# Depthwise convolution over three engines: GpSimd takes one chunk of channels, TensorE keeps one and a part of another

## What was changed

Chunk 2 goes to GpSimd: one multiply-and-add of the bias for the first tap, and for each of the other 30 a multiply into a scratch tile and an addition, 61 instructions, each of which waits for the one before. VectorE takes chunks 0, 1, 3, 4, 5 and the first 23 taps of chunk 6. TensorE takes chunk 7 and the last 8 taps of chunk 6. The matmuls of the mean take the chunks in another order, and VectorE forms the product of chunk 2 in the middle of a pair of chunks.

```diff
@@ -824,7 +824,8 @@
     TAPS = 31
     W = S + 30
     ND = 16
-    FOR_DVE = 6
+    FOR_DVE = (0, 1, 3, 4, 5, 6)
+    FOR_POOL = 2
     SHARED = 8
     HALF = 15
     fence = False
@@ -837,6 +838,7 @@
         self.diag_used = sem("diag_used")
         self.tap_done = sem("tap_done")
         self.last_done = sem("last_done")
+        self.pool_done = sem("pool_done")
         self.conv_act = sem("conv_act")
         self.mean_ready = sem("mean_ready")
         self.centered = sem("centered")
@@ -860,10 +862,10 @@
     def hid_chunk(self, n):
         return self.hid_done, n + 1
 
-    def convolved(self, c):
-
-
-        return self.HALF + (c + 1) * self.TAPS
+    def convolved(self, n):
+
+
+        return self.HALF + (n + 1) * self.TAPS
 
     def sp(self, sp):
         w = self.k.arg["conv_w_pw1"][0]
@@ -890,8 +892,7 @@
                                                 start=q == 0, stop=q == KC - 1)
                 last.then_inc(k.w_used if m else self.up_ready, 1)
         n = 0
-        for c, taps, bank in ((6, range(self.TAPS), 4), (7, range(self.TAPS), 5),
-                              (5, range(self.TAPS - self.SHARED, self.TAPS), 6)):
+        for c, taps, bank in ((7, range(self.TAPS), 5), (6, range(self.TAPS - self.SHARED, self.TAPS), 6)):
             pe.wait_ge(self.u_ready, c + 1)
             for j in taps:
                 pe.wait_ge(self.diag_ready, n + 1)
@@ -899,14 +900,16 @@
                                         stop=j == self.TAPS - 1).then_inc(self.diag_used, 1)
                 n += 1
 
-        for c in (0, 1, 2, 3, 4, 6, 7, 5):
-            if c < 5:
-                pe.wait_ge(self.tap_done, self.convolved(c))
-            elif c == 5:
+        for c in (0, 1, 3, 4, 7, 2, 5, 6):
+            if c == 6:
                 pe.wait_ge(self.last_done, 1)
+            elif c == 7:
+                pe.wait_ge(self.conv_act, 1)
+            elif c == self.FOR_POOL:
+                pe.wait_ge(self.pool_done, self.TAPS)
             else:
-                pe.wait_ge(self.conv_act, c - 5)
-            last = nc.tensor.matmul(k.bank[:, 0, 0:S], k.c("mean"), k.big[:, c, :], start=c == 0, stop=c == 5)
+                pe.wait_ge(self.tap_done, self.convolved(self.FOR_DVE.index(c)))
+            last = nc.tensor.matmul(k.bank[:, 0, 0:S], k.c("mean"), k.big[:, c, :], start=c == 0, stop=c == 6)
         last.then_inc(self.mean_ready, 1)
         for b in range(4):
             pe.wait_ge(self.squared, b + 1)
@@ -919,9 +922,7 @@
 
         def diags(a, b):
             for n in range(a, b):
-                c, j = 6 + n // self.TAPS, n % self.TAPS
-                if n >= 2 * self.TAPS:
-                    c, j = 5, j + self.TAPS - self.SHARED
+                c, j = (7, n) if n < self.TAPS else (6, n - self.SHARED)
                 if n >= self.ND:
                     act.wait_ge(self.diag_used, n - self.ND + 1)
                 nc.scalar.activation(self.diag(n), k.c("ident"), ACT.Copy,
@@ -937,13 +938,9 @@
                                  bias=k.p("conv_b_pw1", KC + c)).then_inc(self.gate_ready, 1)
             if c == 5:
                 diags(0, self.ND)
-        diags(self.ND, self.TAPS + self.ND)
-        for c in (6, 7):
-            act.wait_ge(self.diag_used, (c - 5) * self.TAPS)
-            nc.scalar.activation(k.big[:, c, :], k.bank[:, c - 2, 0:S], ACT.Identity,
-                                 bias=k.p("conv_b_dw", c)).then_inc(self.conv_act, 1)
-            if c == 6:
-                diags(self.TAPS + self.ND, 2 * self.TAPS + self.SHARED)
+        diags(self.ND, self.TAPS + self.SHARED)
+        act.wait_ge(self.diag_used, self.TAPS)
+        nc.scalar.activation(k.big[:, 7, :], k.bank[:, 5, 0:S], ACT.Identity, bias=k.p("conv_b_dw", 7)).then_inc(self.conv_act, 1)
         chain(nc.scalar.activation(k.ss[:, 0:1], k.c("ones")[:, 0:1], ACT.Sqrt))
         for b in range(4):
             act.wait_ge(self.centered, b + 1)
@@ -980,26 +977,25 @@
             tapped["all"] += 1
             tapped[c] = tapped["all"]
 
-        for c in range(self.FOR_DVE):
-            if c <= 4:
-                unit(c)
-            if c == 4:
-                unit(5)
-                unit(6)
+        first = {0: (0,), 1: (1,), 2: (3,), 3: (4,), 4: (5, 6), 5: ()}
+        inside = {1: 2, 4: 7}
+        for n, chunk in enumerate(self.FOR_DVE):
+            for m in first[n]:
+                unit(m)
             for j in range(self.HALF + 1):
-                if c:
-                    tap(c - 1, self.HALF + j)
+                if n:
+                    tap(self.FOR_DVE[n - 1], self.HALF + j)
                 if j < self.HALF:
-                    tap(c, j)
-                if c == 4 and j == 8:
-                    unit(7)
-            if c:
-                assert tapped[c - 1] <= self.convolved(c - 1) == tapped["all"]
+                    tap(chunk, j)
+                if j == 8 and n in inside:
+                    unit(inside[n])
+            if n:
+                assert tapped[self.FOR_DVE[n - 1]] <= self.convolved(n - 1) == tapped["all"]
         for j in range(self.HALF, self.TAPS - self.SHARED):
-            tap(5, j)
-        dve.wait_ge(self.tap_done, tapped[5])
-        dve.wait_ge(self.diag_used, 2 * self.TAPS + self.SHARED)
-        chain(nc.vector.tensor_tensor(k.big[:, 5, :], k.bank[:, 6, 0:S], k.big[:, 5, :], ALU.add), self.last_done)
+            tap(6, j)
+        dve.wait_ge(self.tap_done, tapped[6])
+        dve.wait_ge(self.diag_used, self.TAPS + self.SHARED)
+        chain(nc.vector.tensor_tensor(k.big[:, 6, :], k.bank[:, 6, 0:S], k.big[:, 6, :], ALU.add), self.last_done)
         dve.wait_ge(self.mean_ready, 1)
         for b in range(4):
             x = k.big[:, 2 * b:2 * b + 2, :]
@@ -1011,6 +1007,20 @@
         for b in range(4):
             x = k.big[:, 2 * b:2 * b + 2, :]
             nc.vector.tensor_tensor(x, x, over(k.big[:, 18, :], 2), ALU.mult).then_inc(self.scaled, 1)
+
+    def pool(self, pool, chain):
+        k, nc = self.k, self.k.nc
+        c = self.FOR_POOL
+        acc = k.big[:, c, :]
+        pool.wait_ge(self.u_ready, c + 1)
+        for j in range(self.TAPS):
+            w = k.p("conv_w_dw", j * KC + c)
+            if j == 0:
+                chain(nc.gpsimd.tensor_scalar(acc, self.shifted(c, j), w, k.p("conv_b_dw", c), ALU.mult, ALU.add), self.pool_done)
+            else:
+                tmp = k.wk[:, 4096 + j % 2 * S:4096 + (j % 2 + 1) * S]
+                chain(nc.gpsimd.tensor_scalar(tmp, self.shifted(c, j), w, None, ALU.mult))
+                chain(nc.gpsimd.tensor_tensor(acc, tmp, acc, ALU.add), self.pool_done)
 
 
 class Heads(Stage):
```

## The program it belongs to

```python
def conformer_conv(h, w_pw1, b_pw1, w_dw, b_dw, ln_g, ln_b, w_pw2, b_pw2):
    val, gate = jnp.split(h @ w_pw1 + b_pw1, 2, axis=-1)
    u = val * jax.nn.sigmoid(gate)
    u = lax.conv_general_dilated(u, w_dw[:, None, :], window_strides=(1,),
        padding=((CONV_WIDTH - 1, 0),), dimension_numbers=("NWC", "WIO", "NWC"),
        feature_group_count=D_MODEL) + b_dw          # depthwise, 31 taps, causal
    u = jax.nn.silu(layer_norm(u, ln_g, ln_b))
    return u @ w_pw2 + b_pw2
```

## Baseline

| | |
|---|---|
| median of 3 runs | 3199.21 us (3197.68 to 3199.83) |
| the profiled execution | 3198.27 us, span 3196.6 us |
| busy: TensorE, VectorE, ScalarE, GpSimd | 93%, 28%, 15%, 0% of the span |
| the stage of the change | from about 262 us (first matmul of the module 263.08) to 365.4 us (first matmul behind it) |

### Its profile

One profiled execution on the slowest core, in us unless ns is written; L12 is line 12 of the kernel. 1 busy time (PEld: TensorE's weight loads), 2 busy tenths in 40 slices (PEclk: granted clock), 3 DMA queues, 4 the chain that ended last, 5 costly groups with the idle time before them and its releaser, 6 DMA issues. The chain is left out here.

```text
span 3196.6 us, 34077 instructions
## 1 busy us (share of the span) xinstructions
PE 2965.3 (93%) x14305; PEld 2290.9 (72%) x14305; DVE 899.9 (28%) x1928; ACT 464.0 (15%) x863; POOL 0.2 (0%) x4
## 2 busy tenths in 40 slices
PE   7998899999898997789999988899899699999997
PEld 6887788888787886568888877799788343443443
DVE  2117511111153112222015414255401322222232
ACT  1001400000042000122000002234300101001001
POOL 0000000000000000000000000000000000000000
PEclk9999999999999999899999999899899799999999
DMA  7443244444343442135544443244252599999996
GB/s 235 157 145 132 67 144 158 145 158 149 101 118 119 158 146 90 48 87 131 132 157 134 157 119 81 80 119 119 80 151 90 238 426 426 427 426 426 426 427 255
DMA packets 358885, 590.24 MB, mean 185 GB/s; under 512 B 11376, under 2 KB 315120, under 8 KB 336112
## 3 DMA queue, kind: packets, MB, share of 16 engines
q1 hardware_dynamic: 358064, 586.22, 51.7%
q10 hardware_dynamic: 704, 2.32, 0.2%
HBM read 587.46 MB, written 1.05 MB: 184 GB/s over the span
## 5 line engine op out<-in xcount | busy, mean ns | idle before, releaser
L642 PE MATMUL bank<-hR,ring 128*128 128x256 f32 x3520 | 763.5, 380 | 8.6 <-DVE hR L405 5.6
L642 PEld LDWEIGHTS bank<-hR,ring 128*128 128x128 f32 x3520 | 670.5, 191 | 100.7 <-issue 7.1
L778 PE MATMUL bank<-big,ring 128*128 128x256 f32 x2016 | 440.3, 382 | 4.9 <-ACT big L957 4.3
L778 PEld LDWEIGHTS bank<-big,ring 128*128 128x128 f32 x2016 | 386.1, 192 | 58.3 <-issue 4.7
L2461 PE MATMUL bank<-ring,wk 128*64 128x512 f32 x1408 | 312.7, 597 | 7.8 <-DMA ring<-in_w_expert_gate 7.8
L2461 PEld LDWEIGHTS bank<-ring,wk 128*64 128x64 f32 x1408 | 99.7, 138 | 213.8 <-issue 213.8
L677 DVE TENSOR_TENSOR wk<-bank,rstd 128x512 f32<-128x512 f32 x88 | 60.9, 692 | 484.3 <-PE bank L642 483.9
L1052 PE MATMUL bank<-hT,ring 128*128 128x256 f32 x768 | 178.7, 393 | 18.6 <-DVEq L2674 18.1
L1052 PEld LDWEIGHTS bank<-hT,ring 128*128 128x128 f32 x768 | 150.3, 198 | 43.6 <-DVEq L2674 19.3
L2487 PE MATMUL bank<-big,wk 128*64 128x512 f32 x352 | 155.8, 595 | 15.1 <-ACT wk L2513 15.1
L814 DVE SCALAR_TENSOR_TENSOR xT<-bank,xT 128x512 f32<-128x512 f32 x36 | 24.9, 692 | 459.4 <-PE bank L778 459.4
(11 more groups left out here) (369 smaller groups left out, 2680.5 us busy)
## 6 DMA issues: line engine op xcount, KB each, us to landing
ring<-in_ffn_w_in SPq DMA_DIRECT2D x88, 1024.0 KB
ring<-in_w_expert_gate SPq DMA_DIRECT2D x44, 2048.0 KB
ring<-in_w_expert_up SPq DMA_DIRECT2D x44, 2048.0 KB
ring<-in_w_in SPq DMA_DIRECT2D x96, 512.0 KB
big<-in_w_expert_down SPq DMA_DIRECT2D x44, 1024.0 KB
ring<-in_ffn_w_out SPq DMA_DIRECT2D x20, 2048.0 KB
ring<-in_w_up SPq DMA_DIRECT2D x22, 1024.0 KB
hR<-in_w_expert_down SPq DMA_DIRECT2D x22, 1024.0 KB
```

The costliest lines, as they stand in the source:

```text
L642: last = nc.tensor.matmul(k.bank[:, n % 4, h * S:(h + 1) * S], w[:, c, h * 256 + m * P:h * 256 + (m + 1) * P], k.hR[:, c, :], start=c == 0 ...
L778: return nc.tensor.matmul(k.bank[:, 4 + o // 2, (o % 2) * S:(o % 2 + 1) * S], w[:, c, o * P:(o + 1) * P], self.src[:, n, :], start=n == 0 ...
```

## Expected

The prediction took VectorE and TensorE to bound the depthwise convolution almost equally. From 3199.2 us it subtracted 1.6 for VectorE's wait and added 18.3 for GpSimd's interference: 3215.9, predicted as 3216 us, between 3197 and 3236.

## Measured

Run time went up by 0.52%.

The changed kernel took 3215.12 us (median of 5 runs, 3214.57 to 3216.57) against 3199.21 us before: 15.9 us slower, ratio 1.0052 with a 95% interval of 1.0037 to 1.0066. The prediction was 3216 us.

A forecast was written before the change was run, and what follows sets the result against it.

The forecast's parts named there:

- VectorE has no slack, and its work stays the same: Depthwise convolution: VectorE, busy without a break, cannot absorb a stall, and keeps 178 taps, exactly as many as before.
- The second half: Depthwise convolution: the claim that VectorE keeps 178 taps, exactly as many as before the change.
- Taking 31 taps from TensorE gives back only VectorE's 1.6 us wait: Depthwise convolution: TensorE's 39 remaining taps need 17.0 us, ending near 346; only VectorE's 1.58 us wait is saved.
- The sum: Whole kernel: 3199.2 before, minus 1.6 for the wait, plus 18.3 for interference, gives 3215.9 us.
- GpSimd would have about 61 us for its chunk: Chunk 2 on GpSimd: from its product near 289 until VectorE's end, about 61 us, 1.0 us per instruction.
- The size of the interference: VectorE's taps beside GpSimd: three of four of 61 instructions each cost one 0.40 us tap, 18.3 us at the end.
- The other side: Whole kernel: GpSimd disturbs nobody and ends in its 61 us, 1.6 us gained, 3197.6 us; within 0.2% given 0.25.

## Afterwards

### Why the prediction was right

**The main cause.** The change made the kernel 15.9 us slower (3215.12 against 3199.21 us) because GpSimd's reads of SBUF hold up VectorE's taps, which have two inputs in SBUF, and VectorE then sets the end of the stage. The stage is the depthwise convolution with its layer norm, about 100 us of the kernel. VectorE's 178 taps took 95.9 us instead of 76.4 us. With GpSimd's 61 instructions added to the kernel before and every chunk left where it was, it took 3216.22 us against 3198.45 us. With the changed kernel's partial sums of VectorE kept in PSUM, so that a tap has only one input in SBUF, it took 3194.82 us with GpSimd doing the same work. With GpSimd only writing zeros, 60 fills of the same shape, 29 taps took 11.56 us as before, against 17.80 us beside its reads.

**VectorE has no slack, and its work stays the same.** The second half was right: VectorE did 178 taps at 0.40 us each without a break, and does 178 after. It had a little slack all the same. Its last tap ended 1.6 us before TensorE's, and the mean's matmuls stood behind TensorE's last tap. With GpSimd's work added to the kernel before, the taps took 19.7 us longer (96.1 against 76.4 us) and the stage only 16.0 us. All that slows VectorE beyond these 3.7 us moves the end.

**Taking 31 taps from TensorE gives back only VectorE's 1.6 us wait.** VectorE had waited 1.6 us for TensorE's last tap before it could add TensorE's part of a chunk, and that wait went as forecast, but not for the reason given: with GpSimd's work added and all 70 taps left on TensorE the stage lasts 118.3 us, the same as with 39 taps. The wait went because VectorE was late. The sum also missed a term: with TensorE done before VectorE, seven of the eight matmuls for the mean run before the last chunk is ready, and the wait between VectorE's last sum and the subtraction of the mean fell from 3.03 to 0.86 us, 2.2 us more. The prediction had TensorE's taps start at 329.3 and end near 346 us. In the changed kernel they ended at 369.5 us, as TensorE's whole chunk needs a product of the delayed VectorE, for which it waited 28.6 us. It cost nothing, since VectorE ended 2.8 us later still. With GpSimd left idle in the changed kernel they did start at 329.3, but ended at 349.1: behind a wait of 9.1 us the granted clock was 0.50, the level of 1.2 GHz, in the first 4 us, and 39 taps took 19.7 us instead of 17.0. There TensorE, not VectorE, ended last, and the stage was 3.2 us shorter than before, not 3.8.

**GpSimd would have about 61 us for its chunk.** It took 57.8 us for its 61 instructions, 0.95 us each, and ended at 350.05 us, 22 us before VectorE. It was never waited for.

**The size of the interference.** The prediction assumed that three of four GpSimd instructions cost one tap of 0.40 us, 18.3 us. Measured are 19.5 us. The direction was right and rested on a mechanism that the runs show, but the size was a guess that came near by luck: nearly every GpSimd instruction lengthens one tap, a multiplication by 0.21 us (693 against 480 ns) and an addition by 0.47 us (947 ns), and neither costs one tap of 0.40 us. With GpSimd's additions replaced by multiplications of one tensor, so that all its 61 instructions have one input, VectorE lost 12.2 us, 0.20 us for each, and that leaves 0.44 us on average for each addition with two inputs. That the amount read decides fits these numbers; since only one size and two kinds of instruction ran, it is not shown.

The full sum of the stage (interference, the wait for TensorE, the mean) is 19.5 - 1.6 - 2.2 = 15.7 us, and the stage became 16.0 us longer. The prediction's 18.3 - 1.6 = 16.7 us came nearer than its terms deserve, because two errors partly cancel: the interference was taken 1.2 us too small, and the 2.2 us gained at the mean were left out.

**The other side did not come.** That GpSimd would disturb nobody and the time would not change was given one chance in four. Undisturbed taps were seen only with GpSimd idle, with GpSimd writing and reading nothing, and with VectorE's partial sums in PSUM.

The Trainium skill, SBUF — State Buffer, section "Who interferes with whom", says that a VectorE instruction with two SBUF inputs contends with a GpSimd instruction that reads SBUF and not with one that only writes it, and that a VectorE instruction with at most one SBUF input, outside the 2-port perf modes, does not contend. By that rule, the taps of these runs agree on all three points: 0.61 us for a tap against reads, 0.40 us against writes, 0.40 us with the partial sum in PSUM. The first tap of a chunk, another instruction with one input in SBUF, took up to 0.81 us instead of 0.41 beside GpSimd's reads; whether it ran in such a mode no run here shows.

A GpSimd instruction with one input is 0.97 us long in the profile and cost VectorE 0.20 us, and the taps beside GpSimd went on at two thirds of their rate. So VectorE is held up for much less than the span that the profile shows for GpSimd.

### What to carry to other kernels

Work moved to an idle GpSimd is not free where VectorE is the bound: count GpSimd's instructions that read while VectorE runs instructions with two SBUF inputs, and add their price to VectorE's path. Here, with 256 elements per partition, it was 0.2 us for one with one input and 0.4 to 0.5 us for an addition of two. If one of the two inputs of VectorE's instruction can lie in PSUM, try that: here the hold-up went, and the same split became 0.14% faster than the kernel before instead of 0.52% slower. And taking work from one of two engines that end almost together gains little: with GpSimd idle, 31 taps less on TensorE shortened the stage by only 3.2 us.

### What the runs showed of the hardware

- GpSimd's multiplication of one 128x256 tensor by a weight per partition takes longer than its addition of two such tensors. The groups of the changed kernel (busy time, mean ns of one, idle before):

```profile
L1022 POOL TENSOR_SCALAR wk<-wk,par 128x256 f32<-128x256 f32 x30 | 29.2, 973 | 3.0
L1023 POOL TENSOR_TENSOR big<-wk,big 128x256 f32<-128x256 f32 x30 | 22.2, 741 | 2.5
```

  Yet the addition holds up VectorE more than twice as long (0.44 against 0.20 us). The span of a GpSimd instruction is no measure of what it costs VectorE.
- A tap of VectorE with its partial sum in PSUM, read and written, costs what it does in SBUF: 28 in 11.05 us against 29 in 11.56 us, 0.40 us each. The first tap of a chunk is the exception: 0.55 us when it writes to PSUM, 0.41 us when it writes to SBUF.
- After its wait of 28.6 us TensorE ran at the lower clock first. The windows of the changed kernel (start and end, length, busy time and records of each engine, granted clock, share and rate of the DMA):

```profile
350.80:354.00 3.20, 3.20 (x8) 2.57 (x9) 3.20 (x9) 1.05 (x3) 0.00 (x0) 0.51 0.02 5
354.00:369.50 15.50, 15.50 (x73) 13.56 (x72) 15.43 (x40) 10.15 (x24) 0.00 (x0) 1.00 0.00 1
```

  A granted clock of 0.51 is the level of 1.2 GHz, and 1.00 that of 2.4 GHz. Its 39 taps took 18.67 us where 17.0 us follow from 0.436 us each before. In the changed kernel that stayed hidden behind VectorE. With GpSimd idle it did not: TensorE had waited 9.1 us, its 39 taps took 19.74 us, and it ended last.
